# Subtracting the low weight halves before, not after, the next head's scores, in a float32 transformer on one core

## The edit

In VectorE's part of the mixer `refill()`, which subtracts the low halves for the tiles that TensorE has used, is called at the end of every `dense(...)` piece. Before, the tiles used in step `i` were refilled in step `i + 1`, after `score_unit(i + 1)`. The calls that stood elsewhere go. ScalarE's stream, TensorE's and the others are the same.

```diff
                         used.append(n0 + done)
                     if part + 1 == KINDS[KIND[name]]:
                         evict(name)
+                    refill()
 
                 def refill():
...
                             score_unit(i, (-HSCALE, -HSCALE), tab[:, 128:256], tab, negsinks[:, at:at + 1] if br == 2 else BIG)
-                    refill()
                     if 0 <= i - 1 < NU:
                         row_sums(i - 1, sink=UNITS[i - 1][0] == 2)
...
-                refill()
                 for piece in PIECES[STEPS][:-1]:
                     dense(*piece)
-                    refill()
                 merged_lo(0)
                 dense(*PIECES[STEPS][-1])
-                refill()
                 consumed(n0 + MIX_DOWN)
```

## The computation

```python
z = rms_norm_2(x, g) @ w_in              # q, k, v of three branches, three gates
a = diff_attention(qa, ka, va, ...)      # 4 heads, two softmaxes each
b = nsa_attention(qb, kc, vc, ks, vs, kw, vw, ...)   # 8 heads: selected, window, compressed
c = swa_sink_attention(qc, kc2, vc2, ...)            # 8 heads with a sink
merged = sum(sigmoid(gate_j) * (branch_j @ w_branch_j) for j in range(3))
x = x + merged @ w_out
```

## The kernel as it stood

| what | value |
|---|---|
| median of 3 runs | 3502.2 us (3501.9 to 3504.95) |
| the profiled execution's own time | 3504.95 us |
| its span | 3503.2 us |
| PE busy | 3340.8 us, 95% of the span |
| DVE busy | 1849.7 us, 53% |
| ACT busy | 1564.7 us, 45% |
| chain that ended last | PE 89%, DVE 6%, ACT 3%, issue 1%, DMA 1% |
| L939 DVE, one subtraction for `w_lo` | 2292 ns mean, 543 of them |
| L559 ACT, one copy to `w_hi` | 1917 ns mean, 543 of them |
| PE clock granted, mean | 0.978 |

### Profiler output for the unedited kernel

How to read it: one execution, slowest core, us unless ns; L and a number is a source line. 1 busy time by engine, 2 the same in 40 slices (tenths; PEclk the granted TensorE clock), 3 DMA queues, 4 the chain that set the end, 5 groups by cost and what they waited for, 6 DMA issues and landing times.

```text
span 3503.2 us, 39781 instructions
## 1 busy us (share of the span) xinstructions
PE 3340.8 (95%) x16471; PEld 2777.0 (79%) x16471; DVE 1849.7 (53%) x2387; ACT 1564.7 (45%) x1918; POOL 142.9 (4%) x253
## 2 busy tenths in 40 slices
PE   8999999949999989999999999999999999999998
PEld 6898888837888878878888878986788788967886
DVE  5455454555455455454465454654554655635545
ACT  4344344424444444443344433465444544655444
POOL 0000000002000000000000000022100000121000
PEclk9999999969999999999899999999999999999999
DMA  6545555512555545555455545652455455633553
GB/s 211 191 157 181 182 186 184 169 60 98 183 180 192 182 150 174 189 176 182 150 162 199 174 159 186 184 134 97 144 184 187 153 189 176 168 109 113 188 190 108
DMA packets 323904, 576.24 MB, mean 164 GB/s; under 512 B 45257, under 2 KB 130352, under 8 KB 323596
## 3 DMA queue, kind: packets, MB, share of 16 engines
q1 hardware_dynamic: 321196, 566.71, 49.9%
q0 software_dynamic: 2384, 6.63, 0.7%
q10 hardware_dynamic: 144, 0.35, 0.0%
HBM read 571.53 MB, written 1.08 MB: 163 GB/s over the span
## 4 chain that ended last, share of the span: by engine, by line
PE 89%; DVE 6%; ACT 3%; issue 1%; DMA 1%; SPq 0%; DVEq 0%; ACTq 0%
PE up L1666 20%; PE up L1668 19%; PE up L1667 19%; PE acc L1666 8%; PE acc L1668 8%; PE acc L1667 8%; DVE w_lo L939 2%; ACT w_hi L559 2%; PE up L1941 1%; PE acc L1836 1%; PE up L2157 1%; DVE xT_lo L1051 1%; PE acc L1763 0%; PE acc L1837 0%; PE acc L1843 0%
## 5 line engine op out<-in xcount | busy, mean ns | idle before, releaser
L939 DVE TENSOR_TENSOR w_lo<-raw,w_hi 128x2048 fp32r<-128x2048 f32 x543 | 1244.1, 2292 | 1242.3 <-ACT w_hi L559 1239.2
L559 ACT ACTIVATE w_hi<-raw 128x2048 fp32r<-128x2048 f32 x543 | 1040.7, 1917 | 1482.5 <-PE up L1668 1098.7
L1666 PE MATMUL up<-w_hi,xT_hi 128*128 128x512 f32 (+1 forms) x2500 | 991.7, 397 | 57.0 <-DVE xT_lo L1051 27.1
L1667 PE MATMUL up<-w_lo,xT_hi 128*128 128x512 f32 (+1 forms) x2500 | 981.2, 392 | 0.0
L1668 PE MATMUL up<-w_hi,xT_lo 128*128 128x512 f32 (+1 forms) x2500 | 980.9, 392 | 0.0
L1666 PEld LDWEIGHTS up<-w_hi,xT_hi 128*128 128x128 f32 x2500 | 474.8, 190 | 169.9 <-issue 47.2
L1668 PEld LDWEIGHTS up<-w_hi,xT_lo 128*128 128x128 f32 x2500 | 475.2, 190 | 99.2
L1667 PEld LDWEIGHTS up<-w_lo,xT_hi 128*128 128x128 f32 x2500 | 475.5, 190 | 94.8
L1666 PE MATMUL acc<-w_hi,ff_hi 128*128 128x512 f32 x1216 | 480.5, 395 | 3.5 <-DVE ff_lo L1070 3.5
L1668 PE MATMUL acc<-w_hi,ff_lo 128*128 128x512 f32 x1216 | 474.1, 390 | 0.0
L1667 PE MATMUL acc<-w_lo,ff_hi 128*128 128x512 f32 x1216 | 473.3, 389 | 0.0
(11 more groups left out here) (282 smaller groups left out, 2352.0 us busy)
## 6 DMA issues: line engine op xcount, KB each, us to landing
raw<-in_ffn_down SPq DMA_DIRECT2D x88, 1024.0 KB, 4.8
raw<-in_ffn_gate SPq DMA_DIRECT2D x80, 1024.0 KB, 5.1
raw<-in_ffn_up SPq DMA_DIRECT2D x80, 1024.0 KB, 5.1
raw<-in_ffn_wi SPq DMA_DIRECT2D x80, 1024.0 KB, 5.1
raw<-in_ffn_wo SPq DMA_DIRECT2D x44, 1024.0 KB, 4.9
raw<-in_w_in SPq DMA_DIRECT2D x38, 1024.0 KB, 5.1
raw<-in_conv_w_in SPq DMA_DIRECT2D x24, 1024.0 KB, 5.1
raw<-in_w_branch SPq DMA_DIRECT2D x12, 1024.0 KB, 5.0
```

The lines of the kernel that those rows point to most:

```text
L559: nc.scalar.activation(w_hi[n % RING][:], raw[n % RING][:], ACT.Copy).then_inc(hi_ready, 1)
L939: nc.vector.tensor_tensor(w_lo[n % RING][:], raw[n % RING][:], w_hi[n % RING][:].bitcast(F32), ALU.subtract).then_inc(lo_ready, 1)
L1666: pe.matmul(ps, lh, rh, start=start, stop=False)
L1667: pe.matmul(ps, lh, rl, start=False, stop=False)
```

## Timing with the edit

Slower: a run takes 0.53% more time than it did.

With the change the kernel takes 3522.0 us (median of 6 runs, 3520.4 to 3523.4) against 3503.6 us (6 runs, 3501.9 to 3504.95): a ratio of 1.0053, 95% interval 1.004 to 1.0065, so 18.5 us slower. The profiled execution has a span of 3522.6 us. TensorE ran as many matmuls as before (16471).

The account below looks back on a forecast made before the run. TensorE was taken to bound the mixer. Two passes, each losing 6.4 us around hidT and 1.5 us from step 18, made 16 us more: 3518 us, range 3507 to 3530, with slower at 0.78.

Parts of the forecast that it names:

- The loop and its length: Steps 3 and 4: w_hi, w_lo, scores and exponential close a loop of about 9.4 us, against 7.58 us between score starts.
- the 1.9 us that it names: Steps 3 and 4: each of the two was to lose about 1.9 us to the loop.
- the lead of 3.4 us: Ahead of steps 3 and 4: about 3.4 us from the subtraction before step 3's scores, partly absorbed by a 1.38 us DMA wait.
- Where it hits TensorE: At hidT: ScalarE evicts v late, VectorE's eviction waits for it, and TensorE's wait goes from 1.43 to about 7 us.
- The 0.8 us that it added for the copy behind `hidT`: After hidT: the copy stands behind another subtraction and adds 0.8 us per pass.
- 6.4 were forecast: Around hidT: loss per pass from the longer hidT wait and the later copy behind it, 6.4 us.
- the 5.6 us more at `hidT`: At v's eviction: ScalarE arrives some 5.6 us late, which TensorE's hidT then waits for.
- A wait for `w_lo`: TensorE's steps in the mixer: it waits for no w_lo, so an earlier subtraction has nothing to win unless it frees something else.
- Step 18: Scores go behind the subtraction, exponential and ya come about 1.5 us later, and the 3.36 us wait after ya grows.
- Steps from 7 on: TensorE has about 4.9 us per step and a tile falls due every second step, so the loop should fit.

## Review

### Why the prediction was right

The main cause of the 18.5 us: in the steps that use one or two weight tiles each (steps 2 to 6), the subtraction for `w_lo` now stands ahead of the next unit's scores on VectorE, so scores, exponential, `w_hi` copies, the eviction of the projections `hid0` and `hid1` and the subtraction form one circle over two engines, whose turn takes 9.3 us where TensorE needs 7.6 us per step. TensorE then waits 3.6 us in each pass for ScalarE to evict `hid1` before it may start the projection `v`, and finds its clock at half, for the next 5 us in the first pass and 2.8 us in the second. With only steps 2 to 6 changed the kernel was 13.95 us slower (3516.7 against 3502.8 us, 1.0025 to 1.0059); with all steps but these and step 17 changed it was not slower (3499.4 us, 0.9981 to 1.0). With the whole change but ScalarE's exponential put last in steps 3 to 5, which opens the circle on the other engine, the wait fell to 0.6 us or less and the loss to 9.4 us (3512.2 against 3502.8 us), while that order alone cost nothing (a ratio of 0.9998). So with the circle opened about half of the loss was gone.

- *The direction and the size.* 3518 us was forecast, 3522.0 measured, inside 3507 to 3530. As a difference, 16 us were forecast and 18.5 measured.
- *The loop and its length.* Forecast from the rows as 9.4 us per turn against 7.58 us between scores; the trace after has turns of 9.27 and 9.25 us. This step held; by its own figures a turn loses 1.8 us, not the 1.9 us that it names, and the trace has 1.7. So did the lead of 3.4 us that the subtraction ahead of step 3 gives: the exponential of step 3 came 0.8 us later in a trace where TensorE was by then 2.8 us earlier, that is 3.6 us later against TensorE.
- *Where it hits TensorE.* This step failed. The forecast had TensorE wait for the late eviction of `v`, ahead of `hidT`, the transposes that follow in `v`'s banks. That wait, forecast to go from 1.43 to about 7 us, was 1.16 us in the first pass. The banks that `hid0` and `hid1` occupy are those of `v`, so TensorE met ScalarE's lag one projection earlier, at the start of `v`, with 3.6 us; after that it was itself late, and `hidT` had no more to wait. The forecast counted the lag only where a wait already stood in the profile. The 0.8 us that it added for the copy behind `hidT` came to nothing over both passes: TensorE waited 1.22 and 0.16 us for it, against 0.6 and 0.8 us before.
- *What lies behind the wait.* Also missed: the forecast priced waits alone. Behind the 3.6 us the granted clock was 0.50, and in the first pass 14 of the 24 matmuls for the first half of `v` ran at it; the stretch of step 5 grew by 5.8 us in the first pass, of which 3.6 are the wait and 2.2 the slower matmuls. Up to past `hidT` a pass lost 8.7 and 9.9 us (worked out from the timelines), where 6.4 were forecast. That the total came out near is so in part luck: costs that the forecast did not have stood in for the 5.6 us more at `hidT`, which didn't come.
- *A wait for `w_lo`.* Before, TensorE had none in these steps, and the forecast put it at nothing; a new one of 1.1 us in the first pass and 1.2 in the second came ahead of the second half of `hid1`, since the subtraction for that tile too hangs on the late `w_hi`.
- *Step 18.* The subtraction for the tile of step 17 now stands ahead of the scores of step 18. Forecast were 1.5 us more per pass ahead of the piece after `ya`; that wait went from 3.36 to 4.65 us, 1.3 us more, with step 17 alone changed as well as with all. This held.
- *Steps from 7 on.* The loop was forecast to fit there, with a tile every second step, and it does: the kernel with these steps changed, all but step 17, is no slower.

The eviction of `hid` needs another activation table than the exponential, and the load is part of the loop: 1.28 us in its row, with the eviction starting at 2288.47, right at its end. The Trainium skill, ScalarE: Activation LUTs, section What ACT_TABLE_LOAD costs, gives about 1283 ns for the load, and about 1380 ns of drain besides. The first figure agrees with the 1.28 us of the trace. The second doesn't show here: the `w_hi` copy ends at 2287.16, the load starts at 2287.17. A turn with that drain at the load ahead of the eviction would have been near 10.7 us (9.27 + 1.38), an estimate from that page, and the trace has 9.3.

What stays open is some 6 us: steps 2 to 6 alone cost 13.95 us, step 17 alone 2.2, the other steps -3.4, together 12.8 against 18.5 for the whole. The traces show where: in the stretch to past `hidT` these three parts add up to 3.4 us less and the whole change to 5.1 us more. Behind `hidT` the granted clock was 0.50 for 10.2 us in each pass with the whole change, for 3.4 us in each with steps 2 to 6 alone, and not at all with all steps changed but these and step 17; in the kernel before it was so for 6.8 us, in the first pass only. The wait of 1.1 us for `w_lo` also came only when steps 0 and 1 were changed too. Why the clock stayed low longer wasn't settled, and single executions of one kernel differ by as much.

### What to carry to other kernels

An instruction moved ahead in one in-order engine moves everything behind it back, so the question is not whether its result comes earlier but who waits for what now stands behind it; follow that around until it comes back to the engine or ends, add up one turn, and compare it with the step of the bounding engine. Do this at the steps with the densest work, not at the typical one: 40 of the 46 steps here took the new order at no cost. Then, for the engine that falls behind, look at every eviction it does for banks that the bounding engine takes next, also where the profile before shows no wait.

### What the runs showed of the hardware that was not expected

The cost of a wait of TensorE was not its length alone. Behind 3.61 us of idle time the granted clock was 0.50 from 2298 to 2303 us, which added 2.2 us; behind 1.10 us of idle time at 2289.61 the next matmuls ran at 0.28 us as before it. Nor did the length of a wait alone tell whether the clock fell: in the kernel before, it was 0.50 from 2312.6 to 2319.4 behind a wait of 1.43 us at `hidT`, and stayed at 1.00 from 3030 to 3090 in the second pass, with a wait of 1.48 us at the same place. And the same kernel, with some 117 us of idle time up to 2200 us in both traces, was 5.9 us shorter there in one than in the other: effects of this size are only seen by comparing the same stretch in both traces, or by medians of many runs.
